# First mixer: who copies the probabilities, where Gelu stands, and how the turned attention is split

### Which function is being tuned?

```python
proj = h @ w_in
q, k, v, u = split(proj)
attn = sliding_window_attention(q, k, v, attn_sinks)   # softmax over at most 128 keys
y = gelu(real(C @ states(u)) + u * d)                  # SSM
ssm = y * sigmoid(y @ w_glu + b_glu)                   # GLU
mixed = concatenate([rms_norm(attn, g_attn_out), rms_norm(ssm, g_ssm_out)]) @ w_out
x = x + ga2 * rms_norm(mixed, g_post_mix)
```

### What was edited?

ScalarE copies the probabilities of heads 0 and 1 only, runs the second half's exps and goes to Gelu. VectorE copies those of heads 2 to 7, between its weight panels. TensorE issues the SSM's output products 2 and 3 ahead of most of the attention, and has one dummy matmul into bank 3 ahead of each of the last six heads' values and four behind them. VectorE's scaling of the attention (`attention_out`) moves behind the low parts of y. The turned attention is laid out so that neighbouring k tiles lie in different banks; ScalarE rounds it from PSUM with its gain straight to the high part, and VectorE takes the low part from PSUM by one operation, where a full-precision copy in SBUF stood between. The first output product waits for one k tile instead of two; the gate sums stand ahead of it, and the sums of squares one product earlier.

```diff
@@ -1564,15 +1564,21 @@
             attention_pe(pe, 7)
             pe.wait_ge(m1_evac, 10)
             pe.wait_ge(v_ready, 1)
-            for i in range(8):
-                attention_values_pe(pe, i)
-                if i:
-                    attention_out_pe(pe, i - 1)
-                if i == 1:
-                    output_pe(pe, 2)
-                if i == 4:
-                    output_pe(pe, 3)
-            attention_out_pe(pe, 7)
+            attention_values_pe(pe, 0)
+            attention_values_pe(pe, 1)
+            output_pe(pe, 2)
+            attention_out_pe(pe, 0)
+            attention_out_pe(pe, 1)
+            attention_values_pe(pe, 2)
+            attention_values_pe(pe, 3)
+            output_pe(pe, 3)
+            pe.wait_ge(bu_read, 4)
+            for i in range(2, 8):
+                keep_busy(pe, 3, 1)
+                attention_out_pe(pe, i)
+                if i < 6:
+                    attention_values_pe(pe, i + 2)
+            keep_busy(pe, 3, 4)
 
             pe.wait_ge(y_lo, 4)
             for n in range(4):
@@ -1581,30 +1587,30 @@
             turn_attention_pe(pe)
 
             def out_product(k):
-                pe.wait_ge(m_lo, k // 2 + 1)
+                pe.wait_ge(m_lo, k + 1 if k < 4 else 3 + k // 2)
                 token_product(pe, M1 + 12 + k, h_hi[:, k, :], h_lo[:, k, :], k == 0, k == KT - 1)
 
-            out_product(0)
             pe.wait_ge(sig_done, 4)
             gate_pe(pe, 1, acc_gate_1, (6, 7))
-            out_product(1)
+            out_product(0)
 
             pe.wait_ge(gsq_done, 4)
+            pe.wait_ge(m_lo, 3)
             for m in range(MT):
                 for n in range(4):
                     mm = pe.matmul(bank[4][:, m:m + 1], y_squares[:, n, m * P:(m + 1) * P],
                                    ones[:, 0:1], start=n == 0, stop=n == 3)
             mm.then_inc(gsum_done, 1)
-            out_product(2)
+            out_product(1)
             rows_pe(pe, bank[4], MT, (rms_diag_done, 1), rms_rows)
-            for k in range(3, KT):
+            for k in range(2, KT):
                 out_product(k)
 
         def turn_attention_pe(pe):
             pe.wait_ge(attn_scaled, 2)
             for k in range(4):
                 for m in range(MT):
-                    tr = pe.transpose(bank[4 + k // 2][:, (k % 2) * SEQ + m * P:(k % 2) * SEQ + m * P + P],
+                    tr = pe.transpose(bank[4 + k % 2][:, (k // 2) * SEQ + m * P:(k // 2) * SEQ + m * P + P],
                                       attn[:, m, k * P:(k + 1) * P], ident[:, :])
                 if k % 2:
                     tr.then_inc(attn_turned, 1)
@@ -1650,8 +1656,6 @@
 
             def probabilities(i):
                 act.wait_ge(p_in_psum, i + 1)
-                if i >= 2:
-                    act.wait_ge(pv_done, i - 1)
                 act.activation(p_turned[:, i % 2, :], bank[4 + i % 2][:, 0:384], ACT.Copy).then_inc(p_evac, 1)
 
             def gelu(b):
@@ -1677,11 +1681,9 @@
                            ACT.Copy).then_inc(v_ready, 1)
             exps(0)
             project(9)
-            for i in range(4):
+            for i in range(2):
                 probabilities(i)
             exps(1)
-            for i in range(4, 8):
-                probabilities(i)
             for b in range(4):
                 gelu(b)
             act.wait_ge(gelu_done, 16)
@@ -1698,20 +1700,17 @@
                 act.activation(gate_in[:, n, :], bank[6 + n // 2][:, (n % 2) * SEQ:(n % 2 + 1) * SEQ],
                                ACT.Sigmoid, bias=col("b_glu", n)).then_inc(sig_done, 1)
             for k in range(4):
-                act.wait_ge(attn_turned, k // 2 + 1)
-                act.activation(h32[:, k, :], bank[4 + k // 2][:, (k % 2) * SEQ:(k % 2 + 1) * SEQ],
-                               ACT.Copy, scale=col("g_attn", k)).then_inc(m_evac, 1)
-            for b in range(2):
-                act.wait_ge(m_evac, 2 * b + 2)
-                act.activation(h_hi[:, 2 * b:2 * b + 2, :], h32[:, 2 * b:2 * b + 2, :],
-                               ACT.Copy).then_inc(m_hi, 1)
-            act_panels(act, M1 + 16, 2)
+                act.wait_ge(attn_turned, 2)
+                if k >= 2:
+                    act.wait_ge(m_lo, k - 1)
+                act.activation(h_hi[:, k, :], bank[4 + k % 2][:, (k // 2) * SEQ:(k // 2 + 1) * SEQ],
+                               ACT.Copy, scale=col("g_attn", k)).then_inc(m_hi, 1)
             for n in range(4):
                 act.wait_ge(gated, n + 1)
                 act.activation(y_squares[:, n, :], gated_y[:, n, :], ACT.Square).then_inc(gsq_done, 1)
-            act_panels(act, M1 + 18, 2)
+            act_panels(act, M1 + 16, 4)
             for b in range(2, 4):
-                act.wait_ge(m_evac, 2 * b + 2)
+                act.wait_ge(m_evac, 2 * b - 2)
                 act.activation(h_hi[:, 2 * b:2 * b + 2, :], h32[:, 2 * b:2 * b + 2, :],
                                ACT.Copy).then_inc(m_hi, 1)
             act_panels(act, M1 + 20, 3)
@@ -1787,6 +1786,12 @@
                                         scores[:, head, :].rearrange("p (b k) -> p b k", b=3),
                                         AX.X, ALU.max))
 
+            def probabilities(i):
+                dve.wait_ge(p_in_psum, i + 1)
+                dve.wait_ge(p_evac, i)
+                dve.wait_ge(pv_done, i - 1)
+                dve.tensor_copy(p_turned[:, i % 2, :], bank[4 + i % 2][:, 0:384]).then_inc(p_evac, 1)
+
             def maxima(half):
 
                 most = [by_query(max3.rearrange("p h c -> p c h")[:, c, :], half, 1)[:, :, :, 0] for c in range(3)]
@@ -1830,31 +1835,45 @@
                 if s < 2:
                     split_lo(dve, M1 + 8 + s)
             maxima(1)
-            for j in range(10, 13):
-                split_lo(dve, M1 + j)
-            attention_out()
+            split_lo(dve, M1 + 10)
+            split_lo(dve, M1 + 11)
+            for i in range(2, 8):
+                probabilities(i)
+                if i == 3:
+                    split_lo(dve, M1 + 12)
             for b in range(2):
                 for j in range(2):
                     dve.wait_ge(y_hi, b + 1)
                     k = 4 + 2 * b + j
                     dve.tensor_tensor(h_lo[:, k, :], y32[:, 2 * b + j, :], h_hi[:, k, :].bitcast(F32),
                                       ALU.subtract).then_inc(y_lo, 1)
+            attention_out()
             for j in range(3):
                 split_lo(dve, M1 + 13 + j)
             for m in range(MT):
                 dve.wait_ge(attn_rstd, m + 1)
                 dve.tensor_scalar(attn[:, m, :], attn[:, m, :], stat[:, 32 + m:33 + m], None,
                                   ALU.mult).then_inc(attn_scaled, 1)
-            for n in range(4):
+            def gated_output(n):
                 dve.wait_ge(sig_done, n + 1)
                 dve.tensor_tensor(gated_y[:, n, :].rearrange("p (t i) -> p i t", i=STEP),
                                   gate_in[:, n, :].rearrange("p (i t) -> p i t", i=STEP),
                                   y32[:, n, :].rearrange("p (i t) -> p i t", i=STEP), ALU.mult).then_inc(gated, 1)
-            for b in range(2):
-                dve.wait_ge(m_hi, b + 1)
-                r = slice(2 * b, 2 * b + 2)
-                dve.tensor_tensor(h_lo[:, r, :], h32[:, r, :], h_hi[:, r, :].bitcast(F32),
-                                  ALU.subtract).then_inc(m_lo, 1)
+
+            def attention_low(k):
+                dve.wait_ge(m_hi, k + 1)
+                dve.scalar_tensor_tensor(out=h_lo[:, k, :],
+                                         in0=bank[4 + k % 2][:, (k // 2) * SEQ:(k // 2 + 1) * SEQ],
+                                         scalar=col("g_attn", k), in1=h_hi[:, k, :].bitcast(F32), op0=ALU.mult,
+                                         op1=ALU.subtract).then_inc(m_lo, 1)
+
+            gated_output(0)
+            gated_output(1)
+            attention_low(0)
+            gated_output(2)
+            gated_output(3)
+            for k in range(1, 4):
+                attention_low(k)
             dve_panels(dve, M1 + 16, 2)
             gate_dve(dve, 1, (6, 7), order)
             dve.wait_ge(gsum_done, 1)
@@ -1868,7 +1887,7 @@
                                          op1=ALU.mult).then_inc(m_evac, 1)
             dve_panels(dve, M1 + 18, 2)
             for b in range(2, 4):
-                dve.wait_ge(m_hi, b + 1)
+                dve.wait_ge(m_hi, b + 3)
                 r = slice(2 * b, 2 * b + 2)
                 dve.tensor_tensor(h_lo[:, r, :], h32[:, r, :], h_hi[:, r, :].bitcast(F32),
                                   ALU.subtract).then_inc(m_lo, 1)
```

### Where does the old version spend its time?

The page is one execution under the profiler, slowest core; times in us unless marked ns, Lnnn a source line. Parts: engine busy times, 40 slices in busy tenths (PEclk is TensorE's granted clock), DMA queues, the critical chain, the costliest instruction groups (busy, mean ns, idle before and its releaser), DMA issues.

```text
span 1632.3 us, 28136 instructions
## 1 busy us (share of the span) xinstructions
PE 1542.5 (94%) x10384; PEld 1415.1 (87%) x10384; DVE 1024.4 (63%) x1374; ACT 762.8 (47%) x1216; POOL 211.4 (13%) x254
## 2 busy tenths in 40 slices
PE   3989999978999999999999999999999988999997
PEld 3989989877988888999987799998999978899996
DVE  6897777835766556655567665556555557565554
ACT  2445535553555445444455354445444445354443
POOL 1594192401002111000000000000000000000000
PEclk7999989959999999999999999999999988999999
DMA  9787864223655545655533355553655532245551
GB/s 352 293 295 273 293 258 134 65 79 104 229 198 194 207 160 185 257 190 193 188 122 104 103 190 190 193 186 136 218 181 178 184 110 83 86 162 190 193 190 42
DMA packets 80288, 293.25 MB, mean 180 GB/s; under 512 B 9035, under 2 KB 9388, under 8 KB 79644
## 3 DMA queue, kind: packets, MB, share of 16 engines
q1 hardware_dynamic: 75728, 274.97, 48.2%
q0 software_dynamic: 3712, 15.16, 2.6%
q10 hardware_dynamic: 780, 2.18, 0.5%
HBM read 289.13 MB, written 3.15 MB: 179 GB/s over the span
## 4 chain that ended last, share of the span: by engine, by line
PE 83%; DVE 7%; ACT 4%; issue 2%; DMA 1%; POOL 1%; SPq 0%; DVEq 0%; ACTq 0%
PE bank L207 73%; DVE w_lo L191 2%; DVE arena L788 1%; PE bank L1933 1%; PE bank L1214 1%; DMA arena<-ada 1%; ACT arena L303 1%; ACT w_hi L185 1%; PE bank L2262 1%; PE bank L1946 1%; POOL stat L342 1%; PE bank L410 1%; PE bank L427 1%; PE bank L2284 1%; PE bank L825 1%
## 5 line engine op out<-in xcount | busy, mean ns | idle before, releaser
L207 PE MATMUL bank<-h_hi,w_hi 128*128 128x256 f32 x2376 | 686.7, 289 | 19.7 <-DVE h_lo L1840 7.9
L207 PE MATMUL bank<-h_lo,w_hi 128*128 128x256 f32 x2376 | 677.4, 285 | 0.0
L207 PE MATMUL bank<-h_hi,w_lo 128*128 128x256 f32 x2376 | 677.3, 285 | 0.0
L191 DVE TENSOR_TENSOR w_lo<-raw,w_hi 128x1024 fp32r<-128x1024 f32 x458 | 551.3, 1251 | 120.6 <-ACT w_hi L185 119.8
L207 PEld LDWEIGHTS bank<-h_hi,w_hi 128*128 128x128 f32 x2376 | 461.0, 194 | 35.1 <-DVE h_lo L1840 8.1
L185 ACT ACTIVATE w_hi<-raw 128x1024 fp32r<-128x1024 f32 x458 | 457.5, 1049 | 64.4 <-PE bank L207 32.5
L207 PEld LDWEIGHTS bank<-h_lo,w_hi 128*128 128x128 f32 x2376 | 461.0, 194 | 5.8 <-issue 2.0
L207 PEld LDWEIGHTS bank<-h_hi,w_lo 128*128 128x128 f32 x2376 | 460.7, 194 | 0.0
L632 DVE TENSOR_TENSOR arena<-arena,bank 128x256 f32<-128x256 f32 x132 | 55.3, 419 | 253.5 <-PE bank L207 180.7
L207 PE MATMUL bank<-w_hi,f_hi 128*128 128x512 f32 x528 | 207.4, 393 | 0.2 <-DVE f_lo L637 0.2
L207 PE MATMUL bank<-w_hi,f_lo 128*128 128x512 f32 x528 | 207.0, 392 | 0.0
(11 more groups left out here) (319 smaller groups left out, 1329.6 us busy)
## 6 DMA issues: line engine op xcount, KB each, us to landing
raw<-panels SPq DMA_DIRECT2D x458, 512.0 KB, 4.4
arena<-ada SPq DMA_DIRECT2D x64, 512.0 KB, 5.2
arena<-ada POOLq DMA_DIRECT2D x8, 512.0 KB, 3.8
arena<-rows POOLq DMA_DIRECT2D x4, 512.0 KB, 4.1
spectrum<-arena POOLq DMA_DIRECT2D x2, 1024.0 KB, 7.3
arena<-spectrum POOLq DMA_DIRECT2D x1, 2048.0 KB, 18.3
X<-x_in SPq DMA_DIRECT2D x1, 1024.0 KB, 5.5
arena<-decay ACTq DMA_DIRECT2D x2, 512.0 KB, 5.8
```

The lines of the kernel that those rows point to most:

```text
L191: dve.tensor_tensor(w_lo[:, slot, :], raw[:, slot, :], w_hi[:, slot, :].bitcast(F32), ALU.subtract).then_inc(lo_ready, 1)
L207: last = pe.matmul(out_ap, a, b, start=start and n == 0, stop=stop and n == 2)
```

### How fast was the old version?

| | before |
|---|---|
| median of 3 runs | 1636.94 us (1635.37 to 1637.36) |
| profiled execution, its time | 1634.08 us |
| profiled execution, its span | 1632.3 us |
| TensorE matmul busy | 1542.5 us (94%) |
| VectorE busy | 1024.4 us (63%) |
| ScalarE busy | 762.8 us (47%) |
| GpSimd busy | 211.4 us (13%) |
| mean granted TensorE clock | 0.966 |

### Faster or slower?

The kernel now needs 1.1% less time.

The changed kernel took 1614.23 us, the median of 5 runs (1612.71 to 1623.17), against 1635.37 us for the kernel before beside it; the ratio is 0.9891, 95% interval 0.987 to 0.9911, which is 17.8 us less (14.6 to 21.3 us). Three runs took 1612.7 to 1614.2 us, at a mean granted clock of 0.974 to 0.976; two took 1620.9 and 1623.2 us, at 0.969. The profiled execution belongs to the three (1612.71 us, span 1610.9 us).

What follows compares the result with a forecast made beforehand. The prediction took TensorE at half clock to bound attention once ScalarE's chain was shortened: 6 us there, 4 us from waits behind the GLU product and 2 us from the clock, 12 us in sum, gave 1625 us, range 1616 to 1630.5.

Steps and rivals of the forecast that it cites:

- ScalarE's order of copies, exps and Gelu sets the time: Between scores and GLU product: ScalarE's program order delays Gelu to 347.29; six copies go to VectorE, which was idle there.
- TensorE runs attention at half clock, and nothing ahead of that fall changes much: In attention: TensorE, fully busy at half clock, becomes the limit; the GLU product starts near 350, a gain of 6 us.
- If TensorE is the limit at half clock: Attention: TensorE's work closes the 7.91 us gap, less some 2 us for dummies; 6 us gained there, 1625 us in all.
- 2 us for the dummies: In attention: the ten added dummy matmuls cost TensorE some 2 us of the 7.91 us gap.
- If the clock held, ScalarE's chain bounds: Through attention: ScalarE's chain would bound instead, GLU product near 341.5 if TensorE were free, time near 1617 us; no separate chance.
- The waits of 2.76 and 1.86 us go: Behind the GLU product: the 2.76 us wait goes, and most of the 1.86 us one; 4 us gained.
- The clock dips less in the first output product: First output product: with the idle behind the GLU product gone, the clock should dip less, about 2 us gained.
- VectorE in the loop of transposes might hold each head up: Attention: heads wait for VectorE's copies, clock stays low through GLU and output products; 1641 us; slower overall given 0.03.

### Why was the prediction right in direction and short in size?

The main cause of the measured outcome: ScalarE and VectorE reach the GLU product's inputs sooner, since the copies left ScalarE and Gelu stands directly behind the exps; and TensorE, which would then have been the limit at half clock, keeps its full clock through attention in most runs (three of five, told by their mean clock; one was profiled), since its order no longer waits there. The GLU product begins 19.1 us behind the seventh head's scores instead of 33.4 us. With TensorE's old order put back into the changed kernel the clock fell to half and 1622.3 us were measured against 1634.7 us before: 12.4 us at half clock, of which the part behind the GLU product is some 4.4 us (with that part alone changed the kernel took 1631.3 against 1635.7 us). The changed kernel's own runs lie at 1612.7 to 1614.2 us and at 1620.9 to 1623.2 us, some 8.5 us apart. Not all of that is attention's clock: where the clock fell in the profiled execution of the kernel without its dummies, attention took 25.7 us instead of 19.1, which is 6.6 us, and the seventh head's scores had begun 4.8 us later, in a part that the change leaves alone.

- *ScalarE's order of copies, exps and Gelu sets the time, and VectorE was idle enough to take the copies.* Right: Gelu begins at 332.11 instead of 347.29 us, and VectorE's copies of 0.56 us hold nobody up.
- *TensorE runs attention at half clock, and nothing ahead of that fall changes much; so its own work is the limit and the gain there is 6 us.* This is the step that failed. The clock of before fell at 327.5 us, 2.3 us behind a wait of 1.02 us for the biased scores, and the change puts an output product into just that wait. The prediction took the busy share of 100% at half clock for a given and had no term for the idle microsecond ahead of it. With five dummy matmuls in that wait and nothing else changed, the kernel before kept its full clock 6.7 us longer and took 1628.8 us instead of 1634.7.
- *If TensorE is the limit at half clock: GLU product 6 us earlier, 1625 us in all.* As a condition this was near: with the old order put back, attention was 8.75 us shorter (24.66 against 33.41 us) and the time 1622.3 us. I had taken off 2 us for the dummies, which that kernel does not have.
- *If the clock held, ScalarE's chain bounds, with the GLU product near 341.5 us and 1617 us in all.* I gave this as the other case and thought it the less likely. It was that of the profiled execution: 340.64 us, with a wait of 2.61 us for the low parts of y ahead of it, and 1612.7 us.
- *The waits of 2.76 and 1.86 us go, 4 us.* Right but for a new wait of 0.98 us ahead of the norm's rows: 3.6 us net.
- *The clock dips less in the first output product, 2 us.* Near in size: in the profiled executions the first output product took about 3.2 us against 4.4, which is 1.3 us, and the GLU product, which the term did not name, 7.31 us on the chain against 8.55. That the missing idle time is the reason is not shown: with only the 1.02 us wait filled, the 2.75 us wait ahead of the first output product was still there and the clock stayed at 1.00 in that product. So the size is in part luck.
- *VectorE in the loop of transposes might hold each head up, with 1641 us.* It did not; TensorE has no wait between 322 and 338 us.

The sum was 12 us and the measured gain 17.8 us by the ratio (21 us by the medians): it was short by the clock through attention. The median of 1614.23 us lies below the given range of 1616 to 1630.5 us; the two runs at 1620.9 and 1623.2 us lie inside it, and so does 1619.1 us, which is the ratio times the 1636.94 us from which the prediction started.

What stays open: why the same program sometimes keeps and sometimes loses the clock, as it seems behind the 1.16 us wait for the last q projection that stands ahead of the seventh head's scores. With five more dummy matmuls in that wait, all four runs of the changed kernel had the higher mean clock (1615.1 to 1617.5 us); four runs are few, and the kernel got no faster by it than its better runs. Nor is it shown why a wait of 1.02 us is followed by a fall and one of 1.86 us, later in the same execution, is not. The page "TensorE: Matmul & The Clock Gate" of the Trainium skill, section "What's actually happening", says that the number of slow matmuls at a start varies from run to run of one kernel; the two groups of times here agree with that in kind only, as here it is a fall in the middle of the kernel that varies. What the ten dummies in attention are worth was not settled either: without them two of four runs held the clock by their mean, at 1616 us.

### What carries over to other kernels?

Where a stretch shows TensorE fully busy at half clock, look back a few microseconds for a wait ahead of the fall, and test it by filling it: useful work or dummy matmuls in one microsecond of idle time can be worth more than the wait itself (here 1.1 us of dummies gained 6 us). Where a chain over another engine and TensorE's clock bound the same stretch in turn, each alone gains only a part, and the forecast needs both cases with a chance each. Look at the spread of the runs beside the mean granted clock: a median over two groups tells of neither.

### What did the runs show of the hardware that was not expected?

Behind a wait of about 1 us the granted clock fell from 1.00 to 0.50 some 2 us later, although TensorE was working again by then: 1.02 us, fall at 327.5 us (before); 1.08 us, fall at 334.2 us (with the 1.02 us wait filled, which is what put the fall off). It is no rule for each wait: behind a wait of 1.86 us ahead of a later output product in the kernel before (ended at 386.67 us), and behind one of 2.75 us in the kernel with the 1.02 us wait filled (ended at 362.67 us), the clock stayed at 1.00. Once fallen, it did not come back while TensorE worked on attention's transposes and 64-column matmuls, busy for nearly all of 20 us in the kernel before (0.50 from 328 to 348 us); in the GLU product it came back 3.0 us after its start in the changed kernel (340.64 to some 343.6 us) and 5.8 us after it in the kernel before (355.81 to some 361.6 us).
